# Retention in a hybrid decoder step: requests for the next head's tables and refills of two weight slots are moved to other steps

**Trace summary.** How to read it: one execution, slowest core, us unless ns; L and a number is a source line. 1 busy time by engine, 2 the same in 40 slices (tenths; PEclk the granted TensorE clock), 3 DMA queues, 4 the chain that set the end, 5 groups by cost and what they waited for, 6 DMA issues and landing times.

```text
span 1224.8 us, 22082 instructions; the slowest of 8 cores (1207.2 to 1224.8 us)
## 1 busy us (share of the span) xinstructions
PE 1161.5 (95%) x7114; PEld 594.5 (49%) x7239; DVE 587.0 (48%) x1026; ACT 477.0 (39%) x1007; POOL 336.2 (27%) x399
## 2 busy tenths in 40 slices
PE   6799999999999999999999999899799799999997
PEld 3545444455554555555444544455355345444443
DVE  3674455442222366556222367566576476312276
ACT  3442233222222444444222256465365366322243
POOL 3432222221000111010333435435334344333300
PEclk9899999999999999999999999999899899999999
DMA  9554111112555786874322043824724634811074
GB/s 225 162 119 73 35 35 36 35 36 39 104 103 104 141 141 103 150 125 83 104 54 43 3 121 130 213 87 162 181 102 150 178 121 120 251 35 35 1 243 186
DMA packets 38430, 133.79 MB, mean 109 GB/s; under 512 B 4784, under 2 KB 9008, under 8 KB 33584
## 3 DMA queue, kind: packets, MB, share of 16 engines
q0 software_dynamic: 10512, 56.63, 27.6%
q1 hardware_dynamic: 27808, 75.77, 18.6%
HBM read 160.03 MB, written 28.98 MB: 154 GB/s over the span
## 4 chain that ended last, share of the span: by engine, by line
PE 78%; DMA 7%; DVE 5%; issue 4%; ACT 2%; POOL 2%; SPq 1%; DVEq 0%; ACTq 0%; POOLq 0%
PE psf L424 71%; DMA pms<-c_qdecX 5%; PE psh L424 5%; PE psh L427 2%; DMA mgd<-xp 2%; DMA arF<-c_cos 1%; ACT th L1022 1%; DVE tf L1194 1%; DVE gaux L1295 1%; DVE arF L1396 1%; DVE th L1031 1%; POOL th L1349 1%; DVE ssb L1018 0%; DVE xbuf L1295 0%; POOL th L1197 0%
## 5 line engine op out<-in xcount | busy, mean ns | idle before, releaser
L424 PE MATMUL psf<-hT,w 128*128 128x512 bf16 (+1 forms) x3304 | 632.5, 342 | 10.0 <-DVE tf L1194 2.3
L424 PEld LDWEIGHTS psf<-hT,w 128*128 128x128 bf16 x3392 | 298.3, 98 | 303.9 <-issue 13.2
L424 PE MATMUL psf<-ob,w 128*128 128x512 bf16 (+1 forms) x901 | 183.8, 346 | 0.2
L600 ACT ACTIVATE tf<-psf,hbg 128x512 f32<-128x512 f32 (+1 forms) x89 | 56.3, 633 | 188.7 <-PE psf L424 184.0
L424 PEld LDWEIGHTS psf<-ob,w 128*128 128x128 bf16 x904 | 81.7, 98 | 84.9
L615 POOL TENSOR_TENSOR mgd<-tf,mgd 128x512 bf16<-128x512 f32 (+1 forms) x79 | 78.8, 1007 | 156.0 <-DVE tf L611 156.0
L611 DVE SCALAR_TENSOR_TENSOR tf<-tf,psf 128x512 f32<-128x512 f32 (+1 forms) x72 | 43.5, 604 | 155.5 <-PE psf L424 145.2
L424 PE MATMUL psf<-w,hT 128*128 128x512 bf16 (+1 forms) x483 | 112.1, 383 | 1.0 <-ACT th L1022 0.8
L1197 POOL TENSOR_TENSOR th<-tf 128x512 bf16<-128x512 f32 x32 | 40.7, 1272 | 141.3 <-DVE tf L1194 141.3
L424 PEld LDWEIGHTS psf<-w,hT 128*128 128x128 bf16 x488 | 48.0, 100 | 54.4 <-issue 6.2
L400 POOL DMA_DIRECT2D w<-wb x37 | 21.1, 570 | 176.0 <-PE psf L424 175.2
(11 more groups left out here) (218 smaller groups left out, 1316.2 us busy)
## 6 DMA issues: line engine op xcount, KB each, us to landing
w<-wb POOLq DMA_DIRECT2D x37, 1024.0 KB, 8.9
mgd<-xp SPq DMA_DIRECT2D x16, 512.0 KB, 8.9
arH<-cmk POOLq DMA_DIRECT2D x12, 512.0 KB, 14.6
arH<-cmv POOLq DMA_DIRECT2D x10, 512.0 KB, 10.2
gaux<-sret SPq DMA_DIRECT2D x8, 512.0 KB, 4.9
xbuf<-sret SPq DMA_DIRECT2D x8, 512.0 KB, 7.2
stgt<-sret SPq DMA_DIRECT2D x8, 512.0 KB, 4.0
hbt<-sret SPq DMA_DIRECT2D x8, 512.0 KB, 5.3
```

What stands on the lines that cost most here:

```text
L424: P.op('pe', lambda e: e.matmul(out, lhsT=lhsT, rhs=rhs, start=start, stop=stop), reads=reads, writes=[wbuf])
L600: P.op('act', lambda e, fg=fg, ti=ti, n=n, bcol=bcol: e.activation(out=tf[ti][:, 0:n], in_=psf[fg][:, 0:n], func=AF.Tanh, bias=hbg[:, bcol ...
```

**Starting point.**

- time, median of 3 runs: 1230.22 us (lowest 1229.18)
- the profiled execution, own time: 1226.59 us
- its span, slowest core: 1224.8 us
- spans of the 8 cores: 1207.2 to 1224.8 us
- TensorE matmul busy: 1161.5 us, 95% of the span
- VectorE, ScalarE, GpSimd busy: 587.0, 477.0, 336.2 us
- DMA, mean: 109 GB/s, 133.79 MB moved
- chain that ended last: PE, DMA: 78%, 7%

**Computes.**

```python
q = rotary(rq.reshape(B, L, RET_HEADS, RET_DK), pos)
k = rotary(rk.reshape(B, L, RET_HEADS, RET_DK), pos) * (RET_DK ** -0.5)
...
def step(S, blk):
    qc, kc, vc = blk
    s = jnp.einsum('bihd,bjhd->bhij', qc, kc) * inner[None]
    o = (jnp.einsum('bhij,bjhe->bihe', s, vc)
         + jnp.einsum('bihd,bhde->bihe', qc, S) * q_dec[None, :, :, None])
    S = (S * chunk_dec[None, :, None, None]
         + jnp.einsum('bjhd,bjhe->bhde', kc * k_dec[None, :, :, None], vc))
    return S, o
...
o = o * lax.rsqrt(jnp.mean(o * o, axis=-1, keepdims=True) + EPS) * ret_norm_g.astype(jnp.float32)
o = o.reshape(B, L, RET_WIDTH).astype(x.dtype) * jax.nn.silu(rg)
y_ret = o @ w_ret_o
```

**Patch.**

`tables(h)` is split. `table_q` asks for qdecX and now for maskSf too, which `samp_a` asked for before; it stands in step g = 3 right behind the projection of k. `table_m` asks for maskX at the old place. In the first three heads the two slots freed at g = 3 are no longer refilled there: they are only counted as free, and the two blocks are asked for in steps g = 1 and g = 2 of the next head, one in each, behind the projection of k.

```diff
-        def tables(h):
+        def table_q(h):
             more = [B_qx] if h == 0 else []
             P.op('sp', lambda e: e.dma_start(out=qdecX, in_=c_qdecX[h].partition_broadcast(128)), writes=[B_qd] + more, dma_sem='hcq')
+            P.op('sp', lambda e: e.dma_start(out=maskSf, in_=c_maskSf[h]), writes=BL_maskSf, dma_sem='hc3')
+
+        def table_m(h):
+            more = [B_qx] if h == 0 else []
             P.op('sp', lambda e: e.dma_start(out=maskX, in_=c_maskX[h]), writes=[B_mk] + more, dma_sem='hcm')
...
         def samp_a(h):
             P.tag = 'ret_s'
             WA, BWA, WB, BWB = ret_w(h)
-            P.op('sp', lambda e: e.dma_start(out=maskSf, in_=c_maskSf[h]), writes=BL_maskSf, dma_sem='hc3')
...
         load_cs(0)
-        tables(0)
+        table_q(0)
+        table_m(0)
...
             ki = prot(i, 256, mid_k)
+            if g == 3 and h < 3:
+                table_q(h + 1)
+            if h > 0 and 1 <= g <= 2:
+                wissue(wstate['done'] + NSLOT - 2 + g)
...
-            if g == 3:
+            if g == 3 and h < 3:
+                wstate['done'] += 2
+            elif g == 3:
                 wdone()
                 wdone()
...
             if g == 3 and h < 3:
-                tables(h + 1)
+                table_m(h + 1)
```

**Forecast.** TensorE was taken to set the pace where the change acts; 21.1 us of waiting plus some 5 us of clock made 26 us gained, with 1 us left for small remainders, giving 1205 us, range 1198 to 1218.

**Outcome.** The edit saved 1.4% of the run time.

The changed kernel takes 1213.28 us (median) where the kernel before took 1229.93 us beside it; the ratio is 0.9861, with a 95% interval of 0.9842 to 0.9880. That is 1.4% less: inside the range given, 8 us above the time named.

A forecast was written before the change was run, and what follows sets the result against it.

The forecast's parts named there:

- The qdecX table is late in transit, not in its request: At the change of head: requested at 766.39, usable only at 785.14; without weight loads expected about 4 us ahead of use.
- Asking a step earlier in the program gives little: The sync queue requests in order and had already reached the qdecX table that early; little gain, no figure given.
- The sum of 26 us, 21.1 us of waiting and about 5 us of clock: At the three changes of head: 21.1 us of TensorE waiting go, full clock saves some 5 us, together 26 us.
- The moved loads fall in steps one and two of a head, one at a time, so I put nothing against them: Weight loads at their new place: blocks needed only at the next head, so no cost was counted.
- Each moved load holds back the state loads of its step, and TensorE with them: Six moved loads, 8.9 us each: 53 us lost against 26 gained, about 1257 us; slower by over 2% given 0.04.
- The rival that the state loads alone keep the table late: Milder miss at the change of head: qdecX stays late without the weight loads, half the gain lost; no separate chance.

**Why the prediction was right, and where it fell short.**

The main cause of the 1.4% is that the two 1 MB weight loads no longer stand beside the sync engine's loads at the change of head. Moving the refills alone gave 1213.17 us against 1230.74 us; moving the tables alone gave 1229.67 us, ratio 1.0000. TensorE's three stops there, 21.1 us on the slowest core, are gone.

- "The qdecX table is late in transit, not in its request": right. With the weight loads gone from the change of head, its median time from request to landing on the slowest core fell from 19.0 to 5.5 us, and it was there about 5 us before its use (asked for at 768.98, at most 7.2 us to land, used at 781.00). The forecast was 4 us.
- "Asking a step earlier in the program gives little": right. The sync engine had been reaching that request as early as its own waits let it, and a new place in the program changes nothing of that: with the tables alone moved, they took as long to land as before, 20.0 us at the median on the slowest core.
- The sum of 26 us, 21.1 us of waiting and about 5 us of clock: right. Over the two steps of the first change of head the same 290 matmuls took 43.14 us before and 40.95 us after, as the granted clock went from 0.93 to 1.00, so 2.2 us of clock beside a stop of 5.6 us, together about the 7.7 us by which the steps are shorter. With every late load out of the way, that is, with the sines asked for at once as well, retention's 15 step intervals (from one multiplication by qdecX to the next) on core 6 take 308.4 us instead of 335.0 us: 26.6 us less, of which the 21.1 us of waiting leave 5.5 us.
- "The moved loads fall in steps one and two of a head, one at a time, so I put nothing against them": this step failed. On the slowest core they cost 10.2 us of those 26.6 us (318.6 us for the 15 intervals), in two steps of 23.45 and 21.45 us instead of 18.7 us and in what followed them. What TensorE waited for there were the sines, which the sync engine asks for only when the cosines have landed, and then sometimes half a microsecond after the weight load: 11.3 us to land instead of 3.7 us. When the sines were asked for at once, the changed kernel took 1201.84 us instead of about 1213 us.
- "Each moved load holds back the state loads of its step, and TensorE with them", the rival that gave 1257 us: the first half came about, the second hardly. ScalarE waited 9.9 us for late states on core 6, but TensorE did not; on core 3 they cost TensorE 2.5 us.
- That the time still lay in the range is in part luck: the sum put nothing against the moved loads, and no rival named the sines.
- The prediction read one core. On cores 1, 2 and 5 of the kernel before, the stop at the change of head came from the sines (13.3, 20.1 and 12.8 us of VectorE waiting), which would have shown ahead of the run that the sines can fall behind a weight load as well as the table.
- The rival that the state loads alone keep the table late did not come about: no core of the changed kernel waited for the table.

Nothing was run that keeps the weight loads' place and only makes them smaller, so how the loss depends on the size of a weight load stays open.

**What to carry to other kernels.**

A large load on one queue delays the small loads that are asked for after it, even on another queue, so a table that is needed soon should be asked for ahead of it. When a large load is moved, look at the new place for every load requested shortly after it on any core, not only for who needs the large one. A request that waits for its neighbour merely because both share a tracked buffer is late by that landing, and whether it then falls behind a large load can be decided by less than a microsecond, differently on each core.

**What the runs showed of the hardware.**

On core 6 of the kernel before, a 64 KB table took 3.8 us to land at its quickest and 19 to 21 us when asked for less than a microsecond after the first of two weight loads, with two state loads ahead of it on its own queue. On core 6 of the kernel after, 256 KB of sines took 3.7 us at the median and 11.3 us when asked for 0.5 us behind a weight load; they landed at 921.00 us, 0.2 us after the weights. The queues of the kernel after, from part 3 of its page (packets, MB, share of 16 engines' span):

```profile
q0 software_dynamic: 10512, 56.63, 29.3%
q1 hardware_dynamic: 27808, 75.77, 19.7%
```

Times 16 and 1210.1 us, and divided by the packets, a packet of the queue that carries the weights holds an engine for 0.54 us on average, one of the sync engine's queue for 0.14 us. An engine that served the two in turn, packet by packet, would give the sync engine's queue 0.14 of 0.68 us, a fifth of its time: an estimate from these two means, and in line with loads that go on only slowly until the weights are in. The Trainium skill, "DMA: Bandwidth & Descriptors", section "Queues, rings and completion order", says that each DMA engine takes the queues that have work in turn, a whole packet at a time. The landing times here, 11.3 us against 3.7 us, agree with that rule; no run here shows the turns themselves.
